# Turning the rows of the first combination: scaled rows through plain transposes in place of products with a scaled identity

## The chip, the cores and the metric

One NeuronCore of a Trainium2 chip runs the whole program. The metric is the device time of one execution in microseconds (us), and the median over runs is compared.

## The reference, cut to what matters

The program is a two-layer model on 528 tokens (16 meta tokens and 512 others) of width 1024, in float32. Each layer is a mixer followed by a hierarchical mixture of experts, each added to the residual `h`. What the change touches lies between the experts of layer 0 and the first projection of layer 1's mixer:

```python
    h = h + y
    h = h + hierarchical_moe(rmsnorm(h, norm_ffn[layer]), ...)   # layer 0: the "combination" adds the two experts' rows of each token
    ...
def rmsnorm(x, g):
    x32 = x.astype(jnp.float32)
    y = x32 * lax.rsqrt(jnp.mean(x32 * x32, axis=-1, keepdims=True) + EPS)
    return (y * g.astype(jnp.float32)).astype(x.dtype)
...
    y = rmsnorm(h, norm_mix[1])
    p = y @ w_in                  # first projection of layer 1: 1024 -> 2560 columns
```

## The kernel before

The tokens lie in five tiles of rows: four of 128 and one of 16 (`h[:, t, :]`, 1024 columns each). After the experts of a layer, a "combination" stage runs, once per layer. Its parts are written per engine and appended to the experts' own streams, without a barrier in between:

- GpSimd waits for `s_all` (all expert rows are in HBM), then issues ten indirect gathers (L1049), two for each tile. In layer 1 there are four tiles and eight gathers.
- VectorE (`vector`, L1069) walks over the tiles in a skewed loop: `add_rows` of tile t (two multiply-adds over 1024 columns, L1057), then the reciprocal of the root of tile t-1 (L219) with `make_diagonal` (the identity times that reciprocal, 128x128, L220), then `scale_half` of tile t-2 (L237: the upper half of the turned tile, times the norm's gain, from PSUM to `yT_c`).
- ScalarE (`scalar`) squares and sums a tile (L176), takes the root (L178) and scales the lower half of the tile of two steps before (`scale_low`, L246).
- TensorE (`tensor`) turns a tile: eight products of a 128x128 block of `h` with the scaled identity (`turn_scaled`, L228), so that the row's scale and the turn come in one product. Ahead of each tile it does products that nobody reads (`keep_busy`, L283): eight ahead of the first tile and two ahead of each other.
- SyncE loads the gain's columns, and once gather 7 has landed the first six weight blocks of the next projection (L1036, `c_w`).

Behind the combination of layer 0 stands a barrier, and then the block with the projection of layer 1: TensorE's products (L1889, weights `c_w`, the turned rows `yT_c` streamed) and, between the first and the second of its 20 jobs, a small product (L1873) that waits for constants whose loads SyncE issues from the start of that block (from L1845 on).

In layer 1 the combination ends the program: `vector_out` scales rows with `scale_rows`, with no turning. The scalar stream of the experts (`silu`, the blocks for extra tiles, the wait for the last expert rows, then `act.sem_inc(s_all, 1)` at L980) is one function, which runs in both layers.

Of the kernel before, what the change touches and what calls it, by code (L numbers as in the profile page):

```python
# [10 lines left out]
ALU = mybir.AluOpType  # L11
ACT = mybir.ActivationFunctionType
AX = mybir.AxisListType

P = 128
D = 1024
KC = D // P
# [43 lines left out]
def rows_of(t):  # L61
    return P if t < 4 else META
# [32 lines left out]
def build(nc, A):  # L95
# [23 lines left out]
    with top:  # L119
# [43 lines left out]
        posx, idx = sb("posx", [P, 2, NT], I32), sb("x_rows", [P, PAIRS], I32)  # L163
        s_xt, s_scaled = sem("rows_stored"), sem("router_scaled")
        gcol = sb("gain_columns", [P, KC])

        def on_right(scope, name, shape):
            return scope.enter_context(nc.sbuf_tensor(name, shape, F32, side="right"))
# [44 lines left out]
        def load_column_factors(sp, gain):  # L213
            sp.dma_start(gcol[:, :], gain[0:1, :].rearrange("o (q c) -> (o q) c", c=KC)).then_inc(s_gain, 16)

        def make_diagonal(dve, t):
            r = rows_of(t)
            dve.wait_ge(s_root, t + 1)
            dve_chain.link(dve, dve.reciprocal(inv_root[0:r, t:t + 1], root[0:r, t:t + 1]))  # L219
            dve.tensor_scalar(xn[0:r, t, D - P:D - P + r], ident[0:r, 0:r], inv_root[0:r, t:t + 1], None, ALU.mult).then_inc(s_xn, 1)  # L220

        def turn_scaled(pe, t):
            r, bank = rows_of(t), 2 * t % 8
            pe.wait_ge(s_xn, t + 1)
            hc = h[0:r, t, :].rearrange("p (q c) -> p c q", c=KC)
            for half in range(2):
                for c in range(4):
                    last = pe.matmul(ps[:, bank + half, c * P:c * P + r], hc[:, 4 * half + c, :], xn[0:r, t, D - P:D - P + r],  # L228
                                     start=True, stop=True)
                last.then_inc(s_turned, 1)  # L230

        def scale_half(dve, yT, t, half):
            r = rows_of(t)
# [46 lines left out]
        def keep_busy(pe, count, bank):  # L280

            for _ in range(count):
                pe.matmul(ps[:, bank, :], ident[:, :], ident[:, :].unsqueeze(1).to_broadcast([P, 4, P]), start=True, stop=True)  # L283
# [448 lines left out]
        def expert_phase(L, sems, al, ring, tiles, xgT, xg, s_x, tail, combination_parts):  # L732
# [9 lines left out]
            if True:  # L742
# [93 lines left out]
                with nc.Block() as block:  # L836
# [109 lines left out]
                    @block.scalar  # L946
                    def _(act):
                        route_scalar(act)
                        copy_xT(act, 0)
                        for e in range(NE):  # L950
                            if e:
                                act.wait_ge(s_hd, e)
                            silu(act, e, 2 + e % 2)
                            if e == 0:
                                act.wait_ge(s_known, 1)
                            if e % 2 == 0 and e // 2 + 1 < PAIRS:
                                copy_xT(act, e // 2 + 1)
                        n_extra = act.value_load(xe[0:1, 0:1], min_val=0, max_val=NX)
                        for j in range(AROUND):
                            with act.If(n_extra > j):  # L960
                                copy_xT(act, PAIRS + j, C)
                                act.wait_ge(s_hd, NE + j)
                                silu(act, NE + j, 2)
                                store_y(act, NE + j, j % 2, s_ye[j % 2])
                        for j in range(AROUND):
                            with act.If(n_extra > j):
                                act.wait_ge(s_ye[j % 2], 32 * (j // 2 + 1))
                        with act.If(n_extra > AROUND):
                            for u in range(2):
                                act.wait_ge(s_yo[u], stored + 16 * PAIRS)  # L970
                            with act.Fori(AROUND, n_extra) as j:
                                act.wait_ge(s_tx, PAIRS + j + 1)
                                act.copy(xgT[:, 0, :, C], xT_banks[:, :, C]).then_inc(s_txc, 1)
                                act.wait_ge(s_hd, NE + j)
                                silu(act, NE + j, 2)
                                store_y(act, NE + j, 0, s_eo)
                                act.wait_ge(s_eo, 32 * (j - (AROUND - 1)))
                        for u in range(2):
                            act.wait_ge(s_yo[u], stored + 16 * PAIRS)
                        act.sem_inc(s_all, 1)  # L980
                        combine_scalar(act)
# [40 lines left out]
        def combination(L, tiles, gain, xn, yg, gbc, s_all, yT=None, also=(), store=None):  # L1022
# [46 lines left out]
            def vector(dve):  # L1069
                for t in range(tiles + 2):  # L1070
                    if t < tiles:
                        add_rows(dve, t)
                    if 1 <= t <= tiles:
                        make_diagonal(dve, t - 1)
                    if t >= 2:
                        scale_half(dve, yT, t - 2, 1)

# [8 lines left out]
            def tensor(pe):  # L1086
                if yT is not None:
                    for t in range(tiles):
                        if t == 4:
                            pe.wait_ge(s_low, 1)  # L1090
                            pe.wait_ge(s_high, 1)
                        keep_busy(pe, 2 if t else 8, 2 * t % 8)
                        turn_scaled(pe, t)

            return sync, gpsimd, vector if yT is not None else vector_out, scalar, tensor

# [1491 lines left out]
```

## Time and profile before

| | us |
|---|---|
| median of three runs (lowest, highest) | 1422.52 (1418.93, 1425.18) |
| the profiled execution | 1417.03 |
| its span in the profile | 1414.8 |
| TensorE busy | 1226.5 (87%) |
| VectorE busy | 556.6 (39%) |
| ScalarE busy | 273.4 (19%) |
| mean granted TensorE clock | 0.954 |

The span is what the rows below are measured in: their times run from the span's start, and 2.2 us of the profiled execution lie outside it.

### The profile page before, as it was taken

How to read it: one execution, taken by the hardware profiler on the slowest of the kernel's cores; microseconds unless marked ns; L12 is line 12 of the kernel's file. 1: busy time of each engine (PE TensorE's matmuls, PEld its weight loads, DVE VectorE, ACT ScalarE, POOL GpSimd, SP SyncE). 2: the span in 40 equal slices, each digit the busy share in tenths (PEclk: the TensorE clock that was granted, in tenths of full speed). 3: DMA queues.
4: the chain of work that ended last, by engine and by line, in shares of the span. 5: the costliest groups of instructions: out<-in, count | busy, mean ns of one | idle time of the engine just before them, and what ended most of it. 6: DMA issues, size and time to landing. Idle time of an engine off the chain costs nothing. (4 is left out here: it accounts for less than half of the span.)

```text
span 1414.8 us, 16467 instructions
## 1 busy us (share of the span) xinstructions
PE 1226.5 (87%) x6502; PEld 782.9 (55%) x6502; DVE 556.6 (39%) x1062; ACT 273.4 (19%) x525; POOL 216.1 (15%) x264
## 2 busy tenths in 40 slices
PE   6999899779989997877899998878999999987770
PEld 5784566444556554444688874334364655644540
DVE  2311376642242221114448986276442512211114
ACT  3000455421111111102212121221201111110002
POOL 1100002200032221113000002031200232221102
PEclk9999999989989999998999999989999899999996
DMA  7300029618079999995321400000308799999965
GB/s 249 117 29 1 9 50 329 241 51 343 30 277 414 417 419 417 418 381 196 98 74 62 144 5 0 0 1 1 119 0 352 288 407 418 416 419 417 412 234 201
DMA packets 73593, 298.96 MB, mean 211 GB/s; under 512 B 30141, under 2 KB 30653, under 8 KB 47208
## 3 DMA queue, kind: packets, MB, share of 16 engines
q1 hardware_dynamic: 58728, 271.84, 49.4%
q0 software_dynamic: 14464, 25.49, 5.1%
q8 instruction: 55, 0.90, 0.3%
q10 hardware_dynamic: 320, 0.52, 0.2%
q14 instruction: 26, 0.21, 0.1%
HBM read 290.75 MB, written 48.96 MB: 240 GB/s over the span
## 5 line engine op out<-in xcount | busy, mean ns | idle before, releaser
L774 PE MATMUL ps<-m_w,m_xgT 128*64 128x256 f32 x1056 | 244.6, 386 | 44.5 <-DMA m_w<-in_moe_w 40.2
L775 PE MATMUL ps<-m_w,m_xgT 128*64 128x256 f32 x1056 | 245.4, 386 | 0.0
L774 PEld LDWEIGHTS ps<-m_w,m_xgT 128*64 128x64 f32 x1056 | 144.2, 139 | 137.0 <-issue 77.1
L1889 PE MATMUL ps<-yT_c,c_w 128*128 128x264 f32 x640 | 146.2, 392 | 0.6 <-PEq L836 0.6
L775 PEld LDWEIGHTS ps<-m_w,m_xgT 128*64 128x64 f32 x1056 | 144.2, 139 | 0.0
L792 PE MATMUL ps<-m_w,m_hT 128*64 128x512 f32 x264 | 126.3, 601 | 16.9 <-issue 15.5
L1889 PEld LDWEIGHTS ps<-yT_c,c_w 128*128 128x128 f32 x640 | 123.4, 193 | 23.4 <-issue 1.8
L793 PE MATMUL ps<-m_w,m_hT 128*64 128x512 f32 x264 | 127.4, 605 | 0.0
L859 POOL DMA_INDIRECT ys_rows<-rows,m_y_rows x64 | 63.6, 993 | 352.6 <-DVE rows L822 352.3
L818 DVE COPY m_hT<-ps 128x128 f32<-128x128 f32 x66 | 19.2, 291 | 242.4 <-PE ps L784 242.4
L805 ACT ACTIVATE m_sg<-ps 64x256 f32<-64x256 f32 x66 | 24.8, 375 | 377.6 <-PE ps L775 377.6
L822 DVE COPY rows<-ps 128x512 f32<-128x512 f32 x66 | 45.7, 692 | 130.2 <-PE ps L793 128.2
L1937 DVE SCALAR_TENSOR_TENSOR cc<-glu,cf_w,cc 128x528 f32<-128x528 f32 x120 | 82.6, 761 | 0.0
L1201 PE MATMUL ps<-yT_a,a_w 128*128 128x264 f32 (+2 forms) x352 | 81.5, 395 | 0.6 <-PEq L294 0.6
L1201 PEld LDWEIGHTS ps<-yT_a,a_w 128*128 128x128 f32 x352 | 68.5, 195 | 13.2 <-issue 1.1
L792 PEld LDWEIGHTS ps<-m_w,m_hT 128*64 128x64 f32 x264 | 30.7, 136 | 59.9 <-issue 56.5
L383 PE MATMUL ps<-qkT,mT 128*128 128x512 f32 x128 | 58.4, 611 | 3.8 <-DVE h L409 3.8
L176 ACT ACTIVATE rows<-h 128x1024 f32<-128x1024 f32 (+1 forms) x23 | 24.3, 1056 | 178.3 <-DVE h L2437 88.7
L801 ACT COPY m_xgT<-ps 128x1024 f32<-128x1024 f32 (+1 forms) x34 | 33.6, 987 | 72.8 <-PE ps L766 67.3
L283 PE MATMUL ps<-ident 128*128 128x512 f32 x68 | 41.4, 757 | 4.3 <-issue 3.6
L383 PEld LDWEIGHTS ps<-qkT,mT 128*128 128x128 f32 x128 | 24.3, 195 | 32.7 <-issue 27.9
L2145 PE MATMUL ps<-zt,dft 128*128 128x512 f32 (+1 forms) x80 | 35.7, 597 | 2.9 <-ACT CD L2226 1.5
(349 smaller groups left out, 1724.4 us busy)
## 6 DMA issues: line engine op xcount, KB each, us to landing
m_w<-in_moe_w SPq DMA_DIRECT2D x198, 1024.0 KB, 25.6
ys_rows<-in_zeros SPq DMA_DIRECT2D x24, 512.0 KB, 21.7
c_w<-in_wc SPq DMA_DIRECT2D x20, 512.0 KB, 3.6
a_w<-in_wa SPq DMA_DIRECT2D x13, 512.0 KB, 5.2
xs_rows<-in_zeros SPq DMA_DIRECT2D x8, 512.0 KB, 7.5
qkT<-in_a_w_out SPq DMA_DIRECT2D x8, 512.0 KB, 24.6
xt_rows<-rows SPq DMA_DIRECT2D x8, 512.0 KB, 4.1
h<-in_x SPq DMA_DIRECT2D x4, 512.0 KB, 7.8
```

Of the source, the lines that this page charges most:

```text
L283: pe.matmul(ps[:, bank, :], ident[:, :], ident[:, :].unsqueeze(1).to_broadcast([P, 4, P]), start=True, stop=True)
L383: last = pe.matmul(ps[:, j % OUT_BANKS, :], x[:, k, cols(i - 1)], w, start=k == 0, stop=k == KC - 1)
L774: pe.matmul(ps[C, bank, 0:HID], x[:, c, :], w1[r][:, c, :], start=c == 0, stop=c == KC - 1)
L775: last = pe.matmul(ps[UP, bank, 0:HID], x[:, c, :], w3[r][:, c, :], start=c == 0, stop=c == KC - 1)
L792: pe.matmul(ps[C, 5, :], hT[:, c, :], w2[r][:, c, 0:512], start=c == 0, stop=c == 1)
L793: last = pe.matmul(ps[UP, 5, :], hT[:, c, :], w2[r][:, c, 512:D], start=c == 0, stop=c == 1)
L822: dve.tensor_copy(yb[:, u, :], ps[:, 5, :]).then_inc(s_yd, 1)
L859: pool.indirect_dma_start(ys_halves, bass.IndirectOffsetOnAxis(idy[:, e:e + 1], 0), yb[:, e % 2, :], None, bounds_check=2 * SLOTS - 1, oob ...
L1201: last = pe.matmul(ps[:, 2 * s + n, 0:at.stop - at.start], wr[:, w, c, :], yT[:, c, at], start=c == 0, stop=c == KC - 1)
L1889: last = pe.matmul(ps[:, 2 * s + n, 0:HT], wr[:, j % R, c, :], yT[:, c, n * HT:(n + 1) * HT], start=c == 0, stop=c == KC - 1)
L1937: ins = dve.scalar_tensor_tensor(out=cc[:, c, :], in0=x, scalar=cw[:, c, k:k + 1], in1=cc[:, c, :], op0=ALU.mult, op1=ALU.add)
L2145: pe.matmul(ps[0:r, z_bank(o, m) + g, :], dft[:, g, t, m * P:m * P + r], zt[t][:, g, :], start=t == 0, stop=False)
```

## The change

In the combination of layer 0, VectorE no longer scales the identity but the tile's 1024 columns of `h`, into the row buffer `xn`, and TensorE turns those rows with `turn_rows`, the transposes that the first norm of the program uses already (there L197). The unread products ahead of each tile are gone. In the scalar stream of the experts, one root of a single element is taken ahead of the wait for the last rows, in both layers.

```diff
+        primer = sb("table_primer", [1, 2])
...
-        def make_diagonal(dve, t):
+        def scale_by_root(dve, t):
             r = rows_of(t)
             dve.wait_ge(s_root, t + 1)
             dve_chain.link(dve, dve.reciprocal(inv_root[0:r, t:t + 1], root[0:r, t:t + 1]))
-            dve.tensor_scalar(xn[0:r, t, D - P:D - P + r], ident[0:r, 0:r], inv_root[0:r, t:t + 1], None, ALU.mult).then_inc(s_xn, 1)
-
-        def turn_scaled(pe, t):
-            r, bank = rows_of(t), 2 * t % 8
-            pe.wait_ge(s_xn, t + 1)
-            hc = h[0:r, t, :].rearrange("p (q c) -> p c q", c=KC)
-            for half in range(2):
-                for c in range(4):
-                    last = pe.matmul(ps[:, bank + half, c * P:c * P + r], hc[:, 4 * half + c, :], xn[0:r, t, D - P:D - P + r],
-                                     start=True, stop=True)
-                last.then_inc(s_turned, 1)
+            dve.tensor_scalar(xn[0:r, t, :], h[0:r, t, :], inv_root[0:r, t:t + 1], None, ALU.mult).then_inc(s_xn, 1)
...
+                        act.activation(primer[:, 0:1], eps[0:1, :], ACT.Sqrt)
                         for u in range(2):
                             act.wait_ge(s_yo[u], stored + 16 * PAIRS)
                         act.sem_inc(s_all, 1)
...
-                        make_diagonal(dve, t - 1)
+                        scale_by_root(dve, t - 1)
...
-                        keep_busy(pe, 2 if t else 8, 2 * t % 8)
-                        turn_scaled(pe, t)
+                        turn_rows(pe, t, t, xn, 2 * t % 8)
```

TensorE's stream in the combination of layer 0, before (`ps` is PSUM, `ident` the identity, `rows` the buffer that holds the scaled identity):

```order
L283 MATMUL ps<-ident 128x512 x8
L228 MATMUL ps<-rows,h 128x128 x8
L283 MATMUL ps<-ident 128x512 x2
L228 MATMUL ps<-rows,h 128x128 x8
L283 MATMUL ps<-ident 128x512 x2
```

The same place in the changed kernel, where the four tiles of 128 rows read as one row (`rows` now holds the scaled tile):

```order
L197 MATMUL ps<-ident,rows 128x128 x32
L197 MATMUL ps<-ident,rows 128x16 x8
```

All products of L283 are gone from here, and each tile keeps eight products, now with the identity as the operand that is streamed and with the 128x128 block of scaled rows as the other.

VectorE's stream from the second add of the tiles on, before:

```order
L219 RECIPROCAL inverse_roots<-mean_roots 128x1
L220 TENSOR_SCALAR rows<-ident,inverse_roots 128x128
L1057 SCALAR_TENSOR_TENSOR h<-m_yg,gate,h 128x1024 x2
L219 RECIPROCAL inverse_roots<-mean_roots 128x1
L220 TENSOR_SCALAR rows<-ident,inverse_roots 128x128
L237 TENSOR_TENSOR yT_c<-ps,gain_columns 128x4x128
L1057 SCALAR_TENSOR_TENSOR h<-m_yg,gate,h 128x1024 x2
```

And in the changed kernel (lines have moved by 8 or 9: L1049 is the add, L228 the copy with the gain):

```order
L220 RECIPROCAL inverse_roots<-mean_roots 128x1
L221 TENSOR_SCALAR rows<-h,inverse_roots 128x1024
L1049 SCALAR_TENSOR_TENSOR h<-m_yg,gate,h 128x1024 x2
L220 RECIPROCAL inverse_roots<-mean_roots 128x1
L221 TENSOR_SCALAR rows<-h,inverse_roots 128x1024
L228 TENSOR_TENSOR yT_c<-ps,gain_columns 128x4x128
L1049 SCALAR_TENSOR_TENSOR h<-m_yg,gate,h 128x1024 x2
```

The order is the same, and one instruction for each tile has grown from 128 to 1024 columns.

## Rows read from the trace of the kernel before

**Rows 1.** The page: span.

```profile
span 1414.8 us, 16467 instructions
```

**Rows 2.** Windows of 2 to 4 us: busy time of each engine, then granted clock.

```profile
core 0: us, PE busy (x) PEld busy (x) DVE busy (x) ACT busy (x) POOL busy (x), PEclk, DMA share, GB/s
648.00:650.00 2.00, 1.82 (x2) 0.83 (x3) 0.00 (x0) 0.00 (x0) 0.99 (x1) 0.50 0.07 17
...
674.00:678.00 4.00, 4.00 (x16) 3.17 (x15) 1.37 (x5) 2.38 (x7) 0.00 (x0) 1.00 0.22 88
...
690.00:694.00 4.00, 4.00 (x15) 3.17 (x15) 3.05 (x5) 0.00 (x0) 0.00 (x0) 0.76 0.31 59
```

**Rows 3.** Timeline of layer 0's combination, first tile: start, duration, engine, line.

```profile
638.88 0.38 ACT L805 ACTIVATE m_sg<-ps 64x256 f32<-64x256 f32 x1 [7.40 <-PE ps L775]
...
648.84 0.99 POOL L1049 DMA_INDIRECT m_yg<-ys_rows,posi  x1 [1.70 <-ACTq L980]
...
658.92 1.28 ACT L178 ACT_TABLE_LOAD   x1
...
660.67 0.16 DVE L219 RECIPROCAL inverse_roots<-mean_roots 128x1 f32<-128x1 f32 x1
660.87 0.28 DVE L220 TENSOR_SCALAR rows<-ident,inverse_roots 128x128 f32<-128x128 f32 x1
661.07 2.60 DVE L1057 SCALAR_TENSOR_TENSOR h<-m_yg,gate,h 128x1024 f32<-128x1024 f32 x2
...
661.21 4.08 PE L228 MATMUL ps<-rows,h 128*128 128x128 f32 x16 [2.83 <-DVE rows L220]
...
665.55 2.74 SPq L1036 DMA_DIRECT2D c_w<-in_wc  x6
```

**Rows 4.** The same timeline, a tile in the middle and the end.

```profile
670.53 1.88 PE L283 MATMUL ps<-ident 128*128 128x512 f32 x4
670.73 0.69 DVE L237 TENSOR_TENSOR yT_c<-ps,gain_columns 128x512 f32<-128x512 f32 x1 [1.60 <-PE ps L228]
...
671.34 2.57 DVE L1057 SCALAR_TENSOR_TENSOR h<-m_yg,gate,h 16x1024 f32<-16x1024 f32 x2
...
672.25 3.84 PE L228 MATMUL ps<-rows,h 128*128 128x128 f32 x16
673.95 1.06 ACT L176 ACTIVATE rows<-h 16x1024 f32<-16x1024 f32 x1 [2.80 <-DVE h L1057]
...
675.13 0.29 ACT L178 ACTIVATE mean_roots<-square_sums,eps 16x1 f32<-16x1 f32 x1
...
679.62 1.14 ACT L246 ACTIVATE yT_c<-ps,gain_columns 128x128 f32<-128x128 f32 x4 [3.20 <-PE ps L228]
...
681.33 1.88 PE L283 MATMUL ps<-ident 128*128 128x512 f32 x4
...
685.24 0.77 ACT L246 ACTIVATE yT_c<-ps,gain_columns 128x16 f32<-128x16 f32 x4 [4.48 <-PE ps L228]
687.14 0.23 DVE L237 TENSOR_TENSOR yT_c<-ps,gain_columns 128x64 f32<-128x64 f32 x1 [4.93 <-PE ps L228]
```

**Rows 5.** VectorE's line L1642: count, duration ns minimum/median/maximum, first and last start.

```profile
L1642 DVE TENSOR_SCALAR PT<-PT,at_rc x2: 495/496/497, 174.8 to 176.6; 128x528 f32<-128x528 f32 x2
```

**Rows 6.** Timeline of the first norm: plain transposes and the copies behind them.

```profile
10.17 4.01 PE L197 MATMUL ps<-ident,rows 128*128 128x128 f32 x16 [10.17 <-DVE rows L187]
...
12.15 0.69 DVE L263 COPY yT_a<-ps 128x512 f32<-128x512 f32 x1
...
19.57 1.02 PE L197 MATMUL ps<-ident,rows 16*128 16x16 f32 x8 [0.71 <-DVE rows L187]
...
20.64 0.23 DVE L263 COPY yT_a<-ps 128x64 f32<-128x64 f32 x1 [0.61 <-PE ps L197]
```

**Rows 7.** Timeline of the next block, the projection of layer 1.

```profile
687.70 7.49 PE L1889 MATMUL ps<-yT_c,c_w 128*128 128x264 f32 x25 [0.59 <-PEq L836]
...
701.49 1.41 PE L1873 MATMUL ps<-feat,w1f 33*64 33x265 f32 x4 [4.75 <-DMA neg_time_tail<-in_neg_time]
...
702.83 19.41 PE L1889 MATMUL ps<-yT_c,c_w 128*128 128x264 f32 x80
```

**Rows 8.** Timeline of the combination of layer 1, the program's end.

```profile
1384.00 1.12 ACTq L810 DMA_DIRECT2D ys_rows<-rows  x2
...
1387.84 0.98 POOL L1049 DMA_INDIRECT m_yg<-ys_rows,posi  x1 [23.53 <-ACTq L980]
...
1399.73 0.16 DVE L184 RECIPROCAL inverse_roots<-mean_roots 128x1 f32<-128x1 f32 x1 [0.25 <-ACT mean_roots L178]
```

## The prediction, made before the changed kernel had run

> **What bounds this stretch now.** I read the page first: the span is 1414.8 us [rows 1]. Most of it is experts and projections that the edit leaves alone, so the whole effect must come from the stretch between the last expert row of layer 0 and the barrier ahead of the projection, and from what that stretch hands on. Then the timeline of that stretch [rows 3, 4]. Gathers start at 648.84, VectorE makes the first scaled identity at 660.87, TensorE's first turning product starts at 661.21, and VectorE's last copy ends at 687.14 + 0.23 = 687.37. The barrier releases about 0.3 us later (TensorE's next product starts at 687.70 [rows 7]).
>
> Who is late inside it? Look at the idle times in brackets. VectorE's copies wait for TensorE (1.60 us for a middle tile, 4.93 us for the last), and so do ScalarE's (3.20 us) [rows 4]. TensorE never waits once it has begun: a window of 4 us in the middle shows it busy for 4.00 us at full clock, VectorE for 1.37 us [rows 2]. Its period can be read from the unread products, which start at 670.53 and, two tiles later, at 681.33: 5.40 us for each tile. The products of a tile take 3.84 us and the unread ones 1.88 us, with an overlap of 0.3 us [rows 4]. So from 661 on TensorE sets the end. Before 661 it is gathers, adds and the root.
>
> **What is removed.** Four pairs of unread products lie on that path, and eight more ahead of the first tile lie in a wait and cost nothing. The turning product goes from two passes for each block (16 rows for eight products) to one. TensorE's own demand for each tile falls from 5.40 us to that of a plain transposed tile. The first norm shows one (its first row holds two tiles, 16 products in one pass each): from the first transpose at 10.17 to VectorE's copy of the upper half at 12.15 are 1.98 us, and for the tile of 16 rows 1.07 us, from 19.57 to 20.64 [rows 6]. This was right after the program's start, so it is already the price with a TensorE that has done nothing before; I take it as it stands.
>
> **What is added.** VectorE's scaling has 1024 columns and not 128. Of the same operation the trace has 128 columns in 0.28 us [rows 3] and 528 columns in 0.495 us [rows 5]; that is 0.54 ns for each column, and 1024 columns come to 0.495 + 496 x 0.00054 = 0.76 us. VectorE's next instruction starts about 0.08 us before the end of one (the identity's 0.28 us take 660.87 to 661.07 [rows 3]), so the slot grows from 0.20 to 0.68 us. The upper bound is the rate of the add, which has two inputs: 2.60 / 2 = 1.30 us [rows 3]. I take 0.76 us, from the same operation with the same kind of operands (0.3 us less would need columns at half this price, for which no row speaks).
>
> **VectorE's new chain.** It is now the longest stream: reciprocal 0.20, scaling 0.68, copy 0.60 (670.73 to the add at 671.34), two adds 2.63 (661.07 plus 2.60 and a start): 4.11 us for a tile, against 5.40 before. From the reciprocal at 660.67, which nothing in the edit moves since the adds of the second tile end just there, I count:
>
> - scaling 660.87, adds of tile 2 from 661.55;
> - reciprocal 664.18, scaling, copy of tile 0 at 665.06, adds of tile 3 from 665.66. The second of them, at 666.96, needs gather 7, which had landed by 665.55, when SyncE went on [rows 3];
> - reciprocal 668.29, scaling, copy, adds of tile 4 from 669.77;
> - reciprocal 672.4, scaling of tile 3 until 673.35, copy of tile 2;
> - TensorE turns tile 3 from 673.4 to 675.4 in the sense of the 1.98 us above. Meanwhile ScalarE squares tile 4: from the square to the end of the root it needs 675.13 + 0.29 - 673.95 = 1.47 us [rows 4], so the root is there at 673.9 and the last scaled tile at about 674.95;
> - tile 4 is turned by 676.4, and VectorE's last copy ends at 676.7. ScalarE has three lower halves left from 674.0 on, of 1.14, 1.14 and 0.77 us [rows 4]: 677.0. That is the end.
>
> 677.0 against 687.37 gives **-10.4 us**.
>
> **What the shorter stretch hands on.** The six weight blocks `c_w` are issued from 665.55 on, as before; the 674 to 678 window still moves 88 GB/s, or 0.35 MB, so the last lands about 675 [rows 2], ahead of the projection's new start at 677.3. The projection's first job can run on a half clock: the clock is 0.50 at 648 to 650, after TensorE's pause, and TensorE now stays idle until 662 and then works less than half of each 4.11 us. In the profile before, the same job already runs at 0.76 in part, and afterwards TensorE waits 4.75 us for constants whose issue begins with the block [rows 2, 7]. A product pass of this job takes 19.41 / 80 = 0.243 us at full clock, so 32 passes take 7.8 us, at half clock throughout 15.5 us; the constants come 701.49 - 687.70 = 13.8 us after the start. Even a job that is slow to its end would pass its cover by only 1.7 us. I cost this at 0, bound +1.7 us. Without that cover the price would be what the first half-clock stretch costs, up to 7.7 us.
>
> The Trainium skill (TensorE: Matmul & The Clock Gate, "HAM oscillation - how this bites in real kernels") speaks against the edit: pauses between bursts of products return the array to 1.2 GHz, and the next burst starts cold. The trace agrees on the first half (0.50 after the pause), and by the page alone one would book the slower first job as a loss; the sum by it would be up to 2 us worse, an estimate from half-clock passes of 0.49 us in place of some of the first job's.
>
> **The root of one element.** In layer 0 it moves a table load of 1.28 us ahead of the wait [rows 3]. Before, the load ended at 660.20 and the root at 660.49, while VectorE was on adds until about 660.67: worth 0.0 to 0.2 us, I take 0, since the adds hide it. The new place costs nothing in layer 0: ScalarE's last expert work ends at 639.26 and the gathers' release comes at 648.84, so 1.28 + 0.29 = 1.57 us fit. If they didn't, the first gather would be late by up to 1.57 us.
>
> In layer 1 the load also goes off the path, and there VectorE did wait for the root, 0.25 us [rows 8]: **-0.25 us**. But there ScalarE itself issues the stores of extra tiles, until 1385.12, and the release at 1387.84 comes when they have landed [rows 8], so the load and the root stand right ahead of the increment that lets GpSimd gather. Either the increment overtakes them (cost 0) or it waits for them (+1.57 us). No row tells which. I take 0, because the load is engine work and wait and increment need no result of it. What is queued behind it otherwise is the first gather, and behind that everything up to the end.
>
> The Trainium skill (ScalarE: Activation LUTs, "What ACT_TABLE_LOAD costs") gives the load as about 1283 ns and a drain of about 1380 ns with it. The 1.28 us agree; in the order of rows the root stands 0.01 us behind the load, so no drain is seen here. By the page the cost in layer 1 would be up to 2.95 us in place of 1.57.
>
> **Sum.** -10.4 - 0.25 = -10.6 us on the profiled execution of 1417.03 us (2.2 us outside the span): 1406.4, span 1404.2. The median of the runs lies 5.5 us above the profiled one, at 1422.52, and the forecast for it is 1422.52 - 10.6 = **1412 us**. Bounds: scaling at the add's rate adds 0.54 us in four or five tiles, +2.7 us; the held release +1.57 in layer 1 (twice: +3.1); the first job +1.7; nothing reaches further down than 1 us, by faster transposes. The three runs before span 6 us, so a median can lie 3 us off.
>
> **Rivals.**
>
> 1. *VectorE's scaling at the rate of the add.* For it: the row buffer and `h` are both whole 1024-column rows, which no single-input row shows. Against: 528 columns at 0.495 us. It gives -10.6 + 2.7 = -7.9, or 1414.6.
> 2. *The root of one element holds the gathers.* For it: place and order on ScalarE, above all in layer 1. It gives -9.1 (1413.5), and in both layers -7.5 (1415.0).
> 3. *Slower: the clock stays down in the projection.* If nothing lifts it before job 4, the first job passes its cover by 1.7 us and three more jobs of 32 passes lose 0.243 us for each pass, 23.3 us: +14.4 us net, 1437. It decides from 10.6 - 1.7 = 8.9 us of loss on, or 37 slow passes behind the constants. Against it: the clock was back at full soon after each such pause in the trace (0.50 at 648, 1.00 at 674), and dense products follow.
> 4. *The time is not given up: the next block waits for something with its own clock time*, such as weights that land late or constants whose loads now meet the tail of the `c_w` loads. 2 us lie between. If half the gain is given back: 1417.
>
> **Chances.** Forecast 0.60, rival 1 0.10, rival 2 0.15, rival 3 0.06, rival 4 0.09. A measurement of this kernel can tell about 0.5%, 7.1 us, so faster means below 1415.4. The forecast is there nearly always, rivals 1 and 2 about two times in three, and rival 4 lands within 0.5%. That makes faster 0.72, same 0.20, slower 0.08. The range for 8 in 10: from 1406, the forecast less half the runs' spread and the small terms, to 1419, which takes in rivals 1, 2 and 4.
>
> **What would show it.** In the changed profile: transposes of layer 0's combination about 4.1 us apart and TensorE idle in between; VectorE without waits for TensorE but for the last two copies; the scaling at 0.76 us; the barrier near 677.3; the first job at more than the 0.30 us for each pass that it has now (25 in 7.49 us), followed by a wait for the constants that is shorter than 4.75 us, with 13.8 us from the block's start to L1873's product unchanged; the first gather still at the same distance from the last store in both layers; and no load of a table between the first square and root. I would be wrong if the projection's jobs after the constants ran slower than 7.8 us each for long, if the scaling took over 1.2 us, or if the end moved by less than the barrier did.

## The result, and the profile after

The changed kernel took 1403.72 us (median of four runs, 1402.33 to 1404.35), the kernel before 1422.28 us (four runs, 1418.93 to 1425.18): ratio 0.9879, with a 95% interval of 0.9853 to 0.9904. The forecast was 1412 us with a range of 1406 to 1419. The direction was right, the measured gain (17 us by the ratio, 18.6 us between the medians) was larger than the 10.6 us forecast, and the time fell 2.3 us below the range. Three further sets of the changed kernel, told below, gave 0.9924, 0.9886 and 0.9935.

The page of the profiled execution (1403.26 us), span and TensorE; it answers to [rows 1]:

```profile
span 1401.0 us, 16325 instructions
...
PE 1196.1 (85%) x6430; PEld 762.6 (54%) x6430; DVE 559.0 (40%) x1062; ACT 273.6 (20%) x527; POOL 216.8 (15%) x264
```

The timeline of layer 0's combination after (start, duration, engine, line; in brackets the idle time before and who ended it). Line numbers are those of the changed kernel: L221 is the scaling, L198 the transposes, L228 VectorE's and L237 ScalarE's copies, L1049 the adds, L177 the square, L1880 the projection.

```profile
639.56 1.28 ACT L969 ACT_TABLE_LOAD   x1 [1.77 <-issue]
...
649.05 0.99 POOL L1041 DMA_INDIRECT m_yg<-ys_rows,posi  x1 [3.38 <-ACTq L972]
...
660.11 0.16 DVE L220 RECIPROCAL inverse_roots<-mean_roots 128x1 f32<-128x1 f32 x1
660.31 0.75 DVE L221 TENSOR_SCALAR rows<-h,inverse_roots 128x1024 f32<-128x1024 f32 x1
660.98 2.60 DVE L1049 SCALAR_TENSOR_TENSOR h<-m_yg,gate,h 128x1024 f32<-128x1024 f32 x2
...
661.12 1.97 PE L198 MATMUL ps<-ident,rows 128*128 128x128 f32 x8 [18.01 <-DVE rows L221]
...
664.48 0.68 DVE L228 TENSOR_TENSOR yT_c<-ps,gain_columns 128x512 f32<-128x512 f32 x1
...
668.58 0.68 DVE L228 TENSOR_TENSOR yT_c<-ps,gain_columns 128x512 f32<-128x512 f32 x1
...
668.72 1.97 PE L198 MATMUL ps<-ident,rows 128*128 128x128 f32 x8 [2.13 <-DVE rows L221]
...
672.79 2.96 PE L198 MATMUL ps<-ident,rows 128*128 128x128 f32 x16 [2.10 <-DVE rows L221]
...
673.16 2.95 ACT L237 ACTIVATE yT_c<-ps,gain_columns 128x128 f32<-128x128 f32 x12
...
675.79 0.22 DVE L228 TENSOR_TENSOR yT_c<-ps,gain_columns 128x64 f32<-128x64 f32 x1 [0.30 <-PE ps L198]
...
676.42 8.75 PE L1880 MATMUL ps<-yT_c,c_w 128*128 128x264 f32 x32 [0.67 <-PEq L827]
...
690.06 2.02 PE L1864 MATMUL ps<-feat,w1f 33*64 33x265 f32 x4 [4.89 <-DMA neg_time_tail<-in_neg_time]
692.02 18.17 PE L1880 MATMUL ps<-yT_c,c_w 128*128 128x264 f32 x71
```

Read it against [rows 3, 4]. The waiting has changed sides: VectorE's copies in the middle follow what stands ahead of them without idle time, 4.10 us apart (664.48 to 668.58), and TensorE waits 1.5 to 2.1 us for each further scaled tile. ScalarE's last lower half ends at 673.16 + 2.95 = 676.11, 0.1 us behind VectorE's last copy (676.01), so the two engines end together and ScalarE last, as in the forecast's count. From the first reciprocal to the projection's first product it is 676.42 - 660.11 = 16.31 us; before it was 687.70 - 660.67 = 27.03 us. From the projection to the product with constants it is 13.64 us, before 13.79 us [rows 7].

Windows of 4 us of the changed kernel (granted clock behind the busy times), to set beside [rows 2]:

```profile
668.00:672.00 4.00, 1.97 (x8) 1.57 (x8) 3.90 (x6) 2.40 (x8) 0.00 (x0) 0.50 1.03 415
...
680.00:684.00 4.00, 4.00 (x20) 3.42 (x19) 3.25 (x5) 0.00 (x0) 0.00 (x0) 1.00 0.57 135
...
688.00:692.00 4.00, 1.94 (x4) 0.74 (x4) 0.00 (x0) 0.48 (x1) 0.00 (x0) 0.69 0.41 93
692.00:696.00 4.00, 4.00 (x10) 3.16 (x10) 3.60 (x6) 0.00 (x0) 0.00 (x0) 0.50 0.00 0
```

TensorE turns all five tiles at half clock, VectorE is busy for 3.90 of 4.00 us, and the clock is full again at 680. It falls once more around the end of the wait for the constants (0.69 at 688 to 692, 0.50 at 692 to 696).

The end of layer 1's experts, timeline, to set beside [rows 8]:

```profile
1374.46 1.28 ACT L969 ACT_TABLE_LOAD   x1 [7.65 <-DMA ys_rows<-rows]
1374.60 0.34 SPq L172 DMA_DIRECT2D m_next_gain<-in_norm_final  x1
1374.85 0.98 POOL L1041 DMA_INDIRECT m_yg<-ys_rows,posi  x1 [23.29 <-ACTq L972]
1375.76 0.20 ACT L969 ACTIVATE table_primer<-eps 1x1 f32<-1x1 f32 x1
...
1385.89 0.17 DVE L185 RECIPROCAL inverse_roots<-mean_roots 128x1 f32<-128x1 f32 x1
```

The table load runs from 1374.46 to 1375.74, and SyncE and GpSimd, which both wait for the increment behind it, start at 1374.60 and 1374.85. So the increment overtakes the load, and the early root holds nobody.

### The profile page after: what moved, and what is told of

The parts are those of the page before. It is cut to its first block and busy times, and to the rows that moved or that the text cites. A ratio compares the mean times of both kernels' runs of the same rounds, so it can differ in the third digit from the quotient of the medians.

```text
span 1401.0 us, 16325 instructions
## 1 busy us (share of the span) xinstructions
PE 1196.1 (85%) x6430; PEld 762.6 (54%) x6430; DVE 559.0 (40%) x1062; ACT 273.6 (20%) x527; POOL 216.8 (15%) x264
## 5 line engine op out<-in xcount | busy, mean ns | idle before, releaser
L1880 PE MATMUL ps<-yT_c,c_w 128*128 128x264 f32 x640 | 146.7, 393 | 0.7 <-PEq L827 0.7
L1880 PEld LDWEIGHTS ps<-yT_c,c_w 128*128 128x128 f32 x640 | 123.8, 194 | 23.6 <-issue 1.9
L177 ACT ACTIVATE rows<-h 128x1024 f32<-128x1024 f32 (+1 forms) x23 | 24.3, 1056 | 166.1 <-DVE h L2428 88.7
L198 PE MATMUL ps<-ident,rows 128*128 128x128 f32 (+1 forms) x80 | 16.6, 379 | 36.4 <-DVE rows L221 23.8
L2100 PE MATMUL ps<-FS,dft 128*128 128x512 f32 x64 | 33.0, 675 | 8.7 <-ACT CD L2217 5.1
```

The lines of the kernel that those rows point to most:

```text
L1880: last = pe.matmul(ps[:, 2 * s + n, 0:HT], wr[:, j % R, c, :], yT[:, c, n * HT:(n + 1) * HT], start=c == 0, stop=c == KC - 1)
L2100: pe.matmul(ps[:, filter_bank(m) + g, :], dft[:, g, t, m * P:(m + 1) * P], FS[:, 4 * t + source, :], start=t == 0, stop=False)
```

## The experiments

Two questions were open: does the chain of the combination work as the forecast says, and where do the other 6 us of the 17 come from? For the first the trace of each kernel is read in one stretch, from the first reciprocal of layer 0's combination to the projection's first product ("the stretch" below). For the second the ratios count, each against runs of the kernel before on the same chip.

### The kernel before, unchanged

> The kernel before, unchanged, to see how far two sets of its runs stand apart. Open is where 18.6 us between the medians come from, when the stretch that the change touches became 10.7 us shorter. Theory A (the chain of the combination explains 10.6 to 11 us, the rest is that the runs of the kernel before vary by 6 us and its profiled one was at the fast end): ratio 1.000, single times spread over 1417 to 1425 us. Rival B (the early root is worth more than its 0.25 us) and rival C (the unread products cost more than their place in the chain) expect 1.000 too, but a spread under 2 us, so that the medians mean what they say.

Ratio 0.9995 (0.9975 to 1.0014). The 31 runs of the kernel before in that set lie between 1414.44 and 1427.92 us, with a standard deviation of 3.3 us, and go with the mean granted clock (correlation -0.66: a run at a lower clock is longer). The stretch was 28.26 us here. Single runs of this kernel differ by 13 us and not by 6. Time and clock go together over the whole run; this set does not show which of the two follows the other, nor where in the program.

The stretch of 28.26 us in place of 27.03 us has a cause that the timeline shows. The first pair of unread products behind the first tile ran at a granted clock of 0.50 (window of 664 to 666), and took 3.04 us in place of the 1.88 us of the other pairs:

```profile
665.02 3.04 PE L283 MATMUL ps<-ident 128*128 128x512 f32 x4
...
671.58 1.88 PE L283 MATMUL ps<-ident 128*128 128x512 f32 x4
```

The eight traces that still have the old combination with its unread products line up by this pair: 1.88 to 2.04 us goes with a stretch of 27.02 to 27.26 us, and 2.52 to 3.04 us with 27.74 to 28.26 us.

### The early root alone

```diff
+                        act.activation(primer[:, 0:1], eps[0:1, :], ACT.Sqrt)
                         for u in range(2):
                             act.wait_ge(s_yo[u], stored + 16 * PAIRS)
```

> The kernel before with only the root of one element added ahead of the wait for the last rows, in both layers. Theory A: -0.25 us from the end of layer 1, so 0.9998 and no table load in either combination. Rival B: 3 to 7 us faster, ratio 0.995 to 0.998. If the increment behind it were held by the table load, it would be up to 3.1 us slower, 1.002; the changed kernel's trace already shows gathers that start before the load of layer 1 has ended, so I expect this not to be seen.

Ratio 0.9979 (0.9961 to 0.9998), 3 us, and a stretch of 28.07 us: nothing gained there. This spoke for rival B, so it was looked into further below.

### No unread products, turning products kept

```diff
-                        keep_busy(pe, 2 if t else 8, 2 * t % 8)
                         turn_scaled(pe, t)
```

> The kernel before without the unread products ahead of the turning products; the products with the scaled identity stay. Theory A: TensorE's demand for a tile falls from 5.40 to 3.84 us plus a start of 0.2, VectorE's is 3.64, so TensorE still sets the end and four tiles save 1.4 to 1.55 us each: 5.5 to 6.2 us, ratio 0.996, if a turning pass costs 0.24 us at half clock too, as the first tile's 4.08 us before suggest. Rival C: 10 us or more, 0.993 or lower. If turning passes become twice as long at half clock, a tile takes 7.7 us and it is 7 to 9 us slower.

Ratio 0.9948 (0.9926 to 0.9971), and a stretch of 20.99 us, 6.04 us less than in the first trace of the kernel before. TensorE's turning products and VectorE's last copy in this kernel's timeline:

```profile
661.53 7.92 PE L228 MATMUL ps<-rows,h 128*128 128x128 f32 x32 [17.36 <-DVE rows L220]
...
669.61 11.79 PE L228 MATMUL ps<-rows,h 128*128 128x128 f32 x48 [0.16 <-DVE rows L220]
...
681.43 0.23 DVE L237 TENSOR_TENSOR yT_c<-ps,gain_columns 128x64 f32<-128x64 f32 x1 [3.21 <-PE ps L228]
```

TensorE is the bound still, with one gap of 0.16 us, and two tiles take 7.92 us. The 32 passes after a pause of 17 us cost 0.25 us each, hardly more than the 3.84 us for 16 in [rows 4]. So the removed filler products are 6.0 us of the 10.7 and the plain transposes, with what stands around them, the other 4.7.

### The changed kernel without the early root

```diff
-                        act.activation(primer[:, 0:1], eps[0:1, :], ACT.Sqrt)
```

> The changed kernel without the root of one element. Theory A: 0.0 to 0.5 us slower than the changed kernel, so the same ratio as its 0.9879 within the interval, and by the chain alone 0.9925. Rival B: 3 to 7 us of the gain are gone, 0.990 to 0.993. A and B are told apart by this run and the root alone together: under B the two differ in the same sense, under A both changes are under 0.5 us.

Ratio 0.9929 (0.9904 to 0.9954); the stretch 16.85 us. Set beside 0.9879 this too spoke for rival B.

### The changed kernel again

> The changed kernel as it is, in more runs and beside more runs of the kernel before. Open is whether the gain is the 17 us of its first four runs or the 11 us that the chain of the combination shows. Theory A (the chain, and the rest of the 17 us is spread of the stages that wait for the experts' weights): ratio 0.991 to 0.994, a spread of the single times of 10 us as for the other kernels, and in the trace 16.2 to 16.9 us from the first reciprocal of layer 0's combination to the projection. Rival D (the changed kernel is really 17 us faster by something outside the chain that lies in the whole change together): 0.986 to 0.990 and a spread of 2 us.

Ratio 0.9924 (0.9897 to 0.9951), single times from 1399.74 to 1412.83 us, stretch 16.31 us. So the first four runs, within 2 us of each other, were a narrow sample of a wide spread.

### Unread products put back into the changed kernel

```diff
+                        keep_busy(pe, 2 if t else 8, 2 * t % 8)
                         turn_rows(pe, t, t, xn, 2 * t % 8)
```

> The changed kernel with the unread products back ahead of each tile's transposes. Theory A: TensorE needs 1.6 to 2.0 us for a tile's transposes and 1.9 us for the unread products, less than VectorE's 4.1 us, so three of the four pairs lie in its waits; only the pair ahead of the last tile stands on the path. From the first reciprocal to the projection 17.6 to 18.5 us, 1.2 to 1.9 us more than the changed kernel, with the clock at full through the combination. Rival C (the products cost what they take, wherever they stand): 7 us more, 23 us.

The stretch was 17.21 us, 0.90 us more, and the ratio 0.9934 (0.991 to 0.9958). The timeline of TensorE and ScalarE at the end:

```profile
672.68 1.16 PE L198 MATMUL ps<-ident,rows 128*128 128x128 f32 x8 [1.20 <-DVE rows L221]
...
673.67 1.88 PE L274 MATMUL ps<-ident 128*128 128x512 f32 x4
...
675.49 1.05 PE L198 MATMUL ps<-ident,rows 16*128 16x16 f32 x8
676.13 0.77 ACT L237 ACTIVATE yT_c<-ps,gain_columns 128x16 f32<-128x16 f32 x4 [0.98 <-PE ps L198]
```

Only the pair ahead of the last tile is on the path, as expected; the clock was 0.50 at 662 to 664 and 1.00 at 672 to 674, and not at full throughout as I had expected. The pair cost less than its 1.88 us because at full clock the transposes take 1.16 in place of 1.97 us, which gives part back. The same products that cost 6 us in the kernel before cost 0.9 us here. Rival C falls: they cost what they take only where TensorE is the bound.

### The scaling done twice

```diff
+            dve_chain.link(dve, dve.tensor_scalar(xn[0:r, t, :], h[0:r, t, :], inv_root[0:r, t:t + 1], None, ALU.mult))
             dve.tensor_scalar(xn[0:r, t, :], h[0:r, t, :], inv_root[0:r, t:t + 1], None, ALU.mult).then_inc(s_xn, 1)
```

> The changed kernel with VectorE's scaling of each tile done twice, the second over the first; the output is not the reference's, since rows are scaled by the same root twice only in the sense that the same product is written again, so the values stay. Theory A: VectorE is the bound, so each of four tiles costs 0.67 to 0.8 us more and the small one as much: 19.4 to 20.4 us from the first reciprocal to the projection, 3 to 3.8 us more. If TensorE or ScalarE were the bound after the change, under 1 us more.

The second scaling writes the values of the first, so the output stays the same. The stretch was 19.84 us, 3.53 us more, and the ratio 0.995 (0.9925 to 0.9976). Each extra scaling with its wait takes 0.79 us of VectorE (first scaling at 670.58 - 0.79 = 669.79), and TensorE's waits grow:

```profile
669.79 0.75 DVE L221 TENSOR_SCALAR rows<-h,inverse_roots 128x1024 f32<-128x1024 f32 x1
...
670.58 0.75 DVE L222 TENSOR_SCALAR rows<-h,inverse_roots 128x1024 f32<-128x1024 f32 x1
...
671.39 1.97 PE L198 MATMUL ps<-ident,rows 128*128 128x128 f32 x8 [2.32 <-DVE rows L222]
```

VectorE is the bound after the change: of the five extra scalings, 3.9 us, 3.5 us come out at the end.

### Two versions that try to beat both

```diff
-            if t == 0:
+            if t == 2:
                 dve.wait_ge(s_gain, 16)
...
+        def scale_high(act, yT, t):
+            src = turned(2 * t % 8 + 1, t)
+            act.wait_ge(s_turned, 2 * t + 2)
+            for c in range(4):
+                last = act.mul(yT[:, 4 + c, time_cols(t)], src[:, c, :], gcol[:, 4 + c:5 + c])
+            last.then_inc(s_high, 1)
...
-                    if t >= 2:
+                    if t >= 4:
                         scale_half(dve, yT, t - 2, 1)
...
+                    if yT is not None and t >= 2:
+                        scale_low(act, yT, t - 2)
+                        if t < 4:
+                            scale_high(act, yT, t - 2)
                     if t < tiles:
                         act.wait_ge(s_add, 2 * t + 2)
                         square_and_root(act, t, t, xn)
-                    if yT is not None and t >= 2:
-                        scale_low(act, yT, t - 2)
...
                             if j == 1:
+                                keep_busy(pe, 8, 4)
                                 pe.wait_ge(s_ld, LD)
```

> A version that tries to beat both: ScalarE scales the upper halves of the first two tiles too, and its copies stand ahead of its squares and not behind; and in the projection eight unread products fill part of TensorE's wait for the constants. Theory A: VectorE loses two copies of 0.6 us and ScalarE's tail of three lower halves shrinks to two, so 15.0 to 15.8 us from the first reciprocal to the projection, 0.8 to 1.2 us less than the changed kernel; and the projection's passes behind the constants start at full clock and gain 1.5 to 2 us. In all 2 to 3 us less than the changed kernel, ratio 0.990, which is within what the runs can tell; the trace's stretches decide. If the unread products end later than the constants land, that stretch gets longer than 13.7 us.

The stretch was 15.11 us, 1.2 us less, as expected. But from there to the product with constants it took 16.53 us in place of 13.64: the eight products were too many, because each is two passes.

```profile
684.67 7.03 PE L281 MATMUL ps<-ident 128*128 128x512 f32 x16
...
691.63 1.11 PE L1874 MATMUL ps<-feat,w1f 33*64 33x265 f32 x4
```

The ratio was 0.9918 (0.989 to 0.9946). With four products in place of eight:

> The balanced version with four unread products in place of eight in TensorE's wait for the constants. One of them takes two passes of 0.43 us at full clock, so eight took 7.03 us there and ended 2.8 us too late; four take 3.5 us and fit the wait of 4.9 us. Theory A: 15.1 us from the first reciprocal of layer 0's combination to the projection, as in the first balanced version, 13.4 to 13.8 us from there to the first product with constants, and passes behind it at 0.243 us from the start, 1 to 2 us gained. Against the changed kernel 2 to 3 us less, ratio 0.990 if the changed kernel is at 0.992. If the clock falls all the same in the 1.4 us of waiting that are left, only the 1.2 us in the combination.

```profile
684.76 3.60 PE L281 MATMUL ps<-ident 128*128 128x512 f32 x8
688.93 1.10 PE L1874 MATMUL ps<-feat,w1f 33*64 33x265 f32 x4 [0.57 <-DMA neg_time_tail<-in_neg_time]
```

```profile
688.00:692.00 4.00, 3.43 (x14) 2.24 (x14) 1.73 (x4) 0.24 (x1) 0.00 (x0) 1.00 0.16 24
692.00:696.00 4.00, 4.00 (x20) 3.42 (x19) 2.49 (x4) 1.35 (x2) 0.00 (x0) 1.00 0.01 4
```

Stretch 15.12 us, then 13.34 us, and the clock stays at full where the changed kernel's window of 692 to 696 shows 0.50 and 10 products in place of 20. Its median was 1401.37 us, ratio 0.9861 (0.9832 to 0.9889), the lowest median here; the changed kernel beside it on the same chip had 1407.48 us (0.9886, told below). The intervals of the two ratios overlap, so the gain over the changed kernel rests on the traces. Set beside the trace of that set they locate 1.2 us in the combination, 0.6 us from the block's start to the constants (13.91 against 13.34 us), and 3.3 us from the constants' product to VectorE's first `glu` (11.86 against 8.53 us). That last distance was 10.22 to 11.86 us in the changed kernel's four traces, so filling the wait is worth 1.7 to 3.3 us there, by how the clock stood when the constants came.

### More sets of the changed kernel and of the early root

> The changed kernel once more, to stand beside the balanced version on the same chip, and for the size of its gain. Theory A: ratio 0.991 to 0.994, 16.2 to 16.9 us from the first reciprocal to the projection. Rival D: 0.986 to 0.990.

Ratio 0.9886 (0.986 to 0.9912), stretch 16.32 us: the ratio is that of rival D, with the same stretch as before.

> The early root alone once more. Its first set of runs gave 0.9979 (0.9961 to 0.9998), 3 us, while its trace shows 0.3 to 0.5 us less from the first gather to the first reciprocal of layer 1's combination and nothing else that could be its work. Theory A: 0.9990 to 1.0010 this time. Rival B (the early root is worth 3 us): 0.997 to 0.998 again, and the same stretches of the trace as before do not show where.

Ratio 0.9984 (0.9968 to 0.9999). Twice just clear of 1, then. The next three took it apart.

```diff
-                        act.activation(primer[:, 0:1], eps[0:1, :], ACT.Sqrt)
+                        if L == 0:
+                            act.activation(primer[:, 0:1], eps[0:1, :], ACT.Sqrt)
```

> The kernel before with the early root in layer 0 alone. Theory A (only its place in layer 1's chain counts, 0.4 us, and the rest of the 2 to 3 us is spread): 1.000, within 0.0015. Rival B0 (it is worth 2 us or more in layer 0): 0.9975 to 0.999 and the single root of layer 1 at 1.000.

Ratio 1.0011 (0.999 to 1.0032). With `L == 1` in the condition:

> The kernel before with the early root in layer 1 alone. Theory A: 0.9997, 0.4 us, and 11.0 to 11.5 us from the first gather to the first reciprocal of the last stage, against 11.4 to 11.9 without it. Rival B1 (2 us or more in layer 1): 0.9975 to 0.999.

Ratio 1.0001 (0.998 to 1.0022); from the first gather to the first reciprocal of the last stage 11.53 us. With a copy in place of the root:

> The kernel before with a copy of one element where the early root would stand, in both layers; it needs no table of its own, so the two loads stay behind the first squares. Theory A: 1.000. Rival E (a further instruction there, or the 8 bytes of its tile, moves later code or tiles and that is what the early root's 2 to 3 us are): 0.998, like the root alone. Rival B (the table load): 1.000, and the two single roots together make up 2 to 3 us.

Ratio 0.9994 (0.9974 to 1.0013).

> The changed kernel without the early root, once more. Its first set gave 0.9929 (0.9904 to 0.9954). Theory A: the same as the changed kernel within 0.5 us, so 0.990 to 0.991 by the three sets of that. Rival B: 0.992 to 0.993 again, 2 to 3 us behind it.

Ratio 0.9929 (0.9904 to 0.9954), stretch 16.40 us: with this set still rival B's side. The last three stood side by side on one chip.

> The changed kernel, beside its version without the early root on the same chip. Theory A: both at 0.991 to 0.993, less than 1 us apart. Rival B: 0.988 to 0.990, 3 us or more ahead of the version without.

> The changed kernel without the early root. Theory A: as the changed kernel beside it, within 1 us. Rival B: 0.992 to 0.993 and 3 us or more behind it.

> The kernel before with the early root in both layers, third set. Theory A: 0.9995 to 1.001. Rival B: 0.998 again.

The changed kernel had 1409.37 us, ratio 0.9935 (0.9915 to 0.9954), and the same kernel without the early root 1408.74 us, ratio 0.9929 (0.9907 to 0.995); both stretches were 16.31 us. The early root alone had 0.9991 (0.9967 to 1.0016). So rival B is not confirmed: neither layer alone shows it, the instruction's mere presence doesn't, and side by side there is no difference. It is not refuted either. The three sets of the early root alone average 0.9985, 2 us, the changed kernel's sets without it lie 2 to 3 us behind those with it on average, and the intervals of the single-layer sets, 0.2% or 3 us to either side, are too wide to exclude 1 us in each layer. What the traces do show of it is layer 1's way from the first gather to the first reciprocal: 11.35 to 11.89 us, mean 11.61, in eight traces without a root there, and 11.04 to 11.78 us, mean 11.38, in twelve with one; the two groups overlap. In layer 0, VectorE waited 0.25 and 0.18 us for the first root in two of the three traces of the changed kernel without it, just ahead of the stretch.

The stretch over all traces:

| kernel | traces | the stretch, us |
|---|---|---|
| before, and before with only the early root or a copy added | 8 | 27.02 to 28.26, mean 27.58 |
| before without unread products | 1 | 20.99 |
| changed | 4 | 16.31, 16.31, 16.32, 16.31 |
| changed without the early root | 3 | 16.85, 16.40, 16.31 |
| changed, unread products back | 1 | 17.21 |
| changed, scaled twice | 1 | 19.84 |
| balanced, with eight and with four unread products | 2 | 15.11, 15.12 |

## Why the prediction was off, step by step

- **TensorE sets the end before.** Right: without the unread products it is still the bound, and the stretch falls by just their place in it.
- **The transposes, 1.98 us for a tile and 1.07 us for the small one.** Right: 1.97 us, and 2.96 us for the last two tiles together, at half clock throughout. At full clock, with the unread products put back, they take 1.16 us. The number was read from the first norm, whose windows show a granted clock of 1.00 though the pace is that of half clock (see the last section); the forecast took it as the pace of a TensorE that had done nothing before, and that is what it was.
- **The scaling at 0.76 us.** Right: 0.75 us. Rival 1 falls.
- **VectorE's chain of 4.11 us a tile and -10.4 us.** Measured: 4.10 us a tile, and -10.72 us from the two first profiles. Over all traces it is 27.58 - 16.31 = 11.3 us, since the kernel before took 27.03 us in the profile that the forecast was worked from and up to 28.26 us in others, where the first pair of unread products ran at half clock. This is 0.9 us of the miss.
- **The first job on a half clock at no cost.** The cost of 0 is right, and a part of the reasoning is not. The clock was 0.50 up to 679 and full at 680, the constants came 13.64 us after the block's start, and TensorE waited 4.89 us for them. But the two signs named for it did not come: the job's 32 passes took 8.75 us and not more than before, and the wait was not shorter than 4.75 us. The kernel before, with all its unread products, did not run this job at full clock either. There the 32 passes took 9.05 us, in this window:

```profile
688.00:692.00 4.00, 4.00 (x12) 3.08 (x11) 3.32 (x2) 0.00 (x0) 0.00 (x0) 0.57 0.24 48
```

  The job took 9.05 to 10.27 us in the eight traces of the old combination with unread products, and 8.75 to 10.33 us in the seven of the changed kernel with and without the early root, always with a wait of 3 us or more behind it. What the Trainium skill (TensorE: Matmul & The Clock Gate, "HAM oscillation - how this bites in real kernels") says, that a burst behind a pause starts cold, the changed kernel's trace bears out with 0.50; the wait for the constants hides what it costs. Behind that wait the clock is low in both kernels: the changed one shows 0.50 at 692 to 696, the one before 0.57 in its window of 702 to 706 behind the same wait. Filling the wait with four products kept the clock full there. Rival 3 falls.
- **Nothing given back by the next block.** Right, and rival 4 falls. VectorE's first `glu` reads what the first jobs of the projection have made:

```profile
711.67 0.71 DVE L1968 TENSOR_TENSOR glu<-ps,c_sigmoid 128x528 f32<-128x528 f32 x1 [4.20 <-PE ps L1889]
```

```profile
701.62 0.71 DVE L1959 TENSOR_TENSOR glu<-ps,c_sigmoid 128x528 f32<-128x528 f32 x1 [4.96 <-PE ps L1880]
```

  The first line is the kernel before, the second the changed one. From the first reciprocal of the combination to this point it is 51.00 to 53.27 us, mean 52.33, in the eight traces of the old combination, and 39.58 to 42.09 us, mean 41.12, in the four of the changed kernel: 11.2 us less, as much as the stretch itself gained.
- **The early root: 0 in layer 0, -0.25 us and no hold in layer 1.** The traces agree: -0.23 us by their means, though the two groups overlap, and the increment overtook the load. The whole-kernel times leave room for 2 us more that no trace locates. Rival 2 falls. The load took 1.28 us, and the root stood 0.02 us behind it with no drain to be seen, against the drain that the Trainium skill (ScalarE: Activation LUTs, "What ACT_TABLE_LOAD costs") books with each load.
- **The sum carried to the median, and its lower bound.** This step failed. I had written that "nothing reaches further down than 1 us" and that a median "can lie 3 us off", from three runs that span 6 us. Runs of one and the same kernel span 13 us in one set, and all those of the kernel before in the sets with experiments 1411.20 to 1429.00 us. The two medians of four runs that gave 1403.72 against 1422.28 both lay off their own kernels in the direction of a larger gain: later sets of the changed kernel had medians of 1406.65, 1407.48 and 1409.37 us, all in the range, and those of the kernel before 1417.72 to 1421.21. Of the 8.2 us between the forecast of 1411.9 and the measured 1403.72 us, 2.9 us are the base, 1422.52 us against a mean of 1419.65 us of the five later medians of the kernel before; 0.9 us are the stretch; and 4.4 us are left, by which the first four runs of the changed kernel lay below what the chain gives. Their mean granted clock was 0.945, that of its three later sets 0.940 to 0.942. As far as is known that is a matter of which runs were drawn; the range holds the median of each later set, and neither outcome speaks for or against the chain. The four sets of the changed kernel average 0.9906, or 13 us, and its three sets without the early root, all at 0.9929, say 10 us; 11.3 + 0.2 = 11.5 us lies between.

What stays open: up to 2 us between the 11.5 us that the traces locate and the 13 us of the four sets, which could be the early root's or nothing. The spread of the sets (0.9879 to 0.9935, for one kernel with a stretch that repeats within 0.01 us) is larger. Much of the spread lies ahead of the combination, in code that the edit leaves alone but for the one early root: the first reciprocal of layer 0's combination comes at 657.04 to 660.46 us in the changed kernel's traces, at 663.72 to 664.70 without the early root, at 660.50 and 660.67 in the kernel before, and at 664.56 to 665.65 in the kernel before with the early root in both layers. These 8.6 us were not pursued, and a single profiled time can therefore not be set against another. Two more things in the traces vary and were not pursued: the clock outside the combination, and the time from the last store to the first gather in layer 1, which was 3.8 to 3.9 us in all kernels with the old combination and 4.7 to 5.6 us in seven of eleven with the new one. That second one goes against the gain.

## What to carry to other kernels

Filler products that are to keep TensorE's clock up cost little only while another engine sets the pace (0.9 us here, against 6.0 us where TensorE set it); before keeping them, see in the trace whether the consumer behind them waits, and put them into a wait that exists anyway, with their passes counted. A change of 10 us can be forecast and confirmed in a stretch that repeats far better than that (here within 0.01 us after the change and 1.3 us before it), while the whole kernel's time needs many more runs for the same; so when a range is made from three or four runs, widen it by more than their own spread, on both sides, and check whether four runs that agree within 2 us agree with the next set.

## What the runs showed that I had not expected

Plain transposes react to the clock in the combination: eight take 1.97 us at 0.50 and 1.16 us at 1.00, the latter with the unread products put back. Turning products of the same shape don't. Windows of 2 us from the kernel without unread products, its first tiles at half clock and a later one at full:

```profile
663.00:665.00 2.00, 2.00 (x10) 2.00 (x10) 1.72 (x3) 0.70 (x1) 1.68 (x2) 0.50 0.86 315
...
671.00:673.00 2.00, 2.00 (x10) 2.00 (x10) 1.90 (x4) 0.87 (x4) 0.00 (x0) 1.00 1.03 418
```

Ten weight loads and ten passes fit into 2 us at either level, with the loads busy for all of it. So the unread products, which were there to be ahead of these, could not make them faster.

The granted clock of the first microseconds of a trace does not fit this. Windows of the kernel before, first norm and first projection:

```profile
10.00:12.00 2.00, 1.83 (x8) 1.57 (x8) 1.32 (x3) 1.31 (x5) 0.00 (x0) 1.00 1.01 373
...
24.00:26.00 2.00, 2.00 (x6) 1.59 (x5) 0.00 (x0) 0.00 (x0) 2.00 (x7) 1.00 0.96 232
...
28.00:30.00 2.00, 2.00 (x10) 1.71 (x9) 0.00 (x0) 0.00 (x0) 0.22 (x1) 1.00 0.88 215
```

All three show 1.00, but the transposes go at the pace of 0.50, and the projection's passes, of one shape, come at 6 in 2 us and then at 10. I take the passes as the measure of the clock there, and not the column.

And ScalarE's wait and increment at the end of its stream ran ahead of the end of a table load issued before them: the load began at 1374.46 and lasted 1.28 us, and the engines released by the increment started at 1374.60 and 1374.85.
